# First block-product pair of a gated ConvFFN: weights split ahead of a convolution, second regular pair copied from PSUM and scaled in SBUF

**Profile.** How to read it: one execution, slowest core, us unless ns; L and a number is a source line. 1 busy time by engine, 2 the same in 40 slices (tenths; PEclk the granted TensorE clock), 3 DMA queues, 4 the chain that set the end, 5 groups by cost and what they waited for, 6 DMA issues and landing times.

```text
span 1522.6 us, 28088 instructions
## 1 busy us (share of the span) xinstructions
PE 1380.8 (91%) x12232; PEld 1284.5 (84%) x12232; DVE 912.9 (60%) x1201; ACT 594.5 (39%) x814; POOL 291.3 (19%) x296
## 2 busy tenths in 40 slices
PE   4799999777678988889978999999999999999996
PEld 1699999644467877579867999999999999999996
DVE  2743323457557777752479877777877766343455
ACT  3312212275455453421255444433444434333332
POOL 0000000000022201302415332333333310020123
PEclk7899999899889999999999999999999999999998
DMA  9332111234100002013221311222212237745361
GB/s 344 135 98 70 56 42 50 87 146 161 61 3 3 5 4 68 30 70 126 79 89 47 116 61 66 84 83 84 83 57 70 84 117 254 279 163 175 118 221 68
DMA packets 60345, 150.62 MB, mean 99 GB/s; under 512 B 7144, under 2 KB 29176, under 8 KB 59312
## 3 DMA queue, kind: packets, MB, share of 16 engines
q1 hardware_dynamic: 60224, 148.84, 28.0%
HBM read 124.19 MB, written 23.02 MB: 97 GB/s over the span
## 4 chain that ended last, share of the span: by engine, by line
PE 75%; DVE 14%; ACT 6%; DMA 3%; issue 2%; SPq 1%; DVEq 0%; ACTq 0%
PE ps L711 17%; PE ps L1301 16%; PE ps L1222 16%; PE ps L1232 9%; PE ps L816 4%; DMA raw<-ada 2%; PE ps L1156 2%; PE ps L1125 1%; PE ps L692 1%; DVE Z L2582 1%; ACT S L1393 1%; PE ps L773 1%; SPq L499 1%; PE ps L700 1%; PE ps L1177 1%
## 5 line engine op out<-in xcount | busy, mean ns | idle before, releaser
L711 PE MATMUL ps<-XS,spl 128*128 128x344 f32 x1872 | 296.9, 321 | 7.4 <-DVE XS L2112 7.4
L711 PEld LDWEIGHTS ps<-XS,spl 128*128 128x128 f32 x1872 | 295.6, 189 | 8.2 <-issue 7.1
L1301 PE MATMUL ps<-XS,OPS 128*128 128x344 f32 x1056 | 169.0, 320 | 0.1
L1301 PEld LDWEIGHTS ps<-XS,OPS 128*128 128x128 f32 x1056 | 166.7, 188 | 0.8 <-DVE XS L2642 0.4
L1222 PE MATMUL ps<-XT,OPS 128*128 128x344 f32 x960 | 160.6, 319 | 0.2 <-DVE OPS L2609 0.2
L1232 PE MATMUL ps<-XS,OPS 128*128 128x344 f32 x960 | 158.4, 320 | 0.0
L1232 PEld LDWEIGHTS ps<-XS,OPS 128*128 128x128 f32 x960 | 153.2, 188 | 0.0
L1222 PEld LDWEIGHTS ps<-XT,OPS 128*128 128x128 f32 x960 | 152.5, 188 | 0.5 <-DVE OPS L2609 0.5
L1222 PE MATMUL ps<-XS,OPS 128*128 128x344 f32 x720 | 122.0, 323 | 5.1 <-DVE OPS L2609 5.1
L2105 DVE TENSOR_TENSOR spl<-raw,spl 128x1024 fp32r<-128x1024 f32 x26 | 31.8, 1226 | 154.7 <-ACT spl L1352 154.7
L1222 PEld LDWEIGHTS ps<-XS,OPS 128*128 128x128 f32 x720 | 116.3, 190 | 5.3 <-DVE OPS L2609 5.3
(11 more groups left out here) (373 smaller groups left out, 2243.6 us busy)
## 6 DMA issues: line engine op xcount, KB each, us to landing
raw<-ada SPq DMA_DIRECT2D x48, 512.0 KB, 5.1
raw<-up SPq DMA_DIRECT2D x34, 512.0 KB, 4.4
g_dram<-Z SPq DMA_DIRECT2D x22, 516.0 KB, 6.0
WR<-down SPq DMA_DIRECT2D x22, 512.0 KB, 5.0
WR<-down SPq DMA_DIRECT2D x11, 1024.0 KB, 4.8
raw<-w_in SPq DMA_DIRECT2D x20, 512.0 KB, 3.4
XF<-g_dram SPq DMA_DIRECT2D x28, 344.0 KB, 5.8
GR<-g_dram SPq DMA_DIRECT2D x16, 344.0 KB, 4.5
```

Source lines behind the costliest of these rows:

```text
L711: mm = nc.tensor.matmul(ps[:, 3 * bank_set + t, 0:SL], w[:, a, k * P:(k + 1) * P], x[:, k, b, t * SL:(t + 1) * SL], start=(k == order[0] a ...
L1301: mm = nc.tensor.matmul(ps[:, BANKS[x], 0:SL], w, v, start=(p == 0 and f == 0 and term == 0), stop=(p == PAIRS - 1 and f == 1 and term == 2))
```

**Starting point.**

| quantity | value |
|---|---|
| median of 3 runs | 1527.28 us |
| the profiled execution, its own time | 1524.38 us |
| its span | 1522.6 us |
| TensorE busy (PE) | 1380.8 us, 91% |
| VectorE busy | 912.9 us, 60% |
| ScalarE busy | 594.5 us, 39% |
| GpSimd busy | 291.3 us, 19% |
| TensorE waits listed between 860 and 1523 us | none |
| last regular product (L711 MATMUL, 144 of them) | 809.15 to 831.92 us |
| last low part of the token operands (VectorE L2602) | ends at 831.52 us |
| `conv(1, FC)`: two taps, tail copy, samples (VectorE) | 831.45 to 834.45 us |
| `conv(0, 1)`, the same work | 840.93 to 845.80 us |
| `conv(1, FC + 1)`, the same work | 846.28 to 849.28 us |

**Computes.**

```python
def _conv_ffn(h, conv_prev, P):
    T = h.shape[1]
    u = h @ P['ffn_w_up']
    ext = jnp.concatenate([conv_prev.astype(u.dtype), u], axis=1)
    z = P['ffn_conv_b']
    for j in range(CONV_WIDTH):          # CONV_WIDTH = 3
        z = z + ext[:, j:j + T] * P['ffn_conv_w'][j]
    za, zb = jnp.split(z, 2, axis=-1)
    return (jax.nn.silu(za) * zb) @ P['ffn_w_down'], ext[:, T:]
```

**Patch.** ScalarE copies job 3 from PSUM to `U[:, 0]` right behind `silu(0)`, splits B1 and T12, copies job 4 to `U[:, 1]` once `conv(1, FC)` has read the old contents, splits B2, and scales both halves from SBUF into `Z` after the gate store and the gate product. VectorE makes the low parts of B1 and T12 ahead of `conv(1, FC)` and `gated_up(0)`, and that of B2 behind them. Both convolutions of pair 1 now wait for `z_scaled`, whose counts grow by two for the later pairs.

```diff
+            def copy_up(c, job, bank_set):
+                act.wait_ge(s("ffn_mm"), job)
+                act.wait_ge(s("conv_done"), c + 1)
+                nc.scalar.activation(slices(U[:, c]), three(bank_set), ACT.Copy).then_inc(s("up_out"), 1)
...
             silu(0)
-            for name in WEIGHTS[:3]:
+            copy_up(0, 3, 0)
+            for name in WEIGHTS[:2]:
                 weights_hi(2, name)
+            copy_up(1, 4, 1)
+            weights_hi(2, "B2")
             act.wait_ge(s("g_out"), 16)
-            evac_up(0, 1, 3, 0)
+            act.wait_ge(s("up_out"), 4)
+            scale_z(0, 1)
+            act.wait_ge(s("g_done"), 1)
+            scale_z(1, FC + 1)
...
             for n in range(2, FC):
-                if n == 2:
-                    evac_up(1, FC + 1, 4, 1)
-                else:
+                if n > 2:
                     scale_za(n - 1)
                 block_out(n, "P1", p1[:])
                 weights_hi(n, "T34")
...
+            for name in WEIGHTS[:2]:
+                weights_lo(2, name)
             conv(1, FC, "up_out", 2)
             gated_up(0)
-            for name in WEIGHTS[:3]:
-                weights_lo(2, name)
-            conv(0, 1, "up_out", 3)
+            weights_lo(2, "B2")
+            conv(0, 1, "z_scaled", 1)
...
-                    conv(1, FC + n - 1, "z_scaled", 2 * n - 5)
+                    conv(1, FC + n - 1, "z_scaled", 2 * n - 3)
                 dve.wait_ge(*block_copied(n, "p1"))
                 block_in(n, "P6", u2[:], p1)
                 if n > 2:
-                    conv(0, n - 1, "z_scaled", 2 * n - 4)
+                    conv(0, n - 1, "z_scaled", 2 * n - 2)
                 else:
-                    conv(1, FC + 1, "up_out", 4)
+                    conv(1, FC + 1, "z_scaled", 2)
                 weights_lo(n, "T34")
```

More of the change, by code:

```diff
@@ L2679, in _ @@
             last_block(FC - 1)
-            conv(1, 2 * FC - 1, "z_scaled", 2 * FC - 5)
-            conv(0, FC - 1, "z_scaled", 2 * FC - 4)
+            conv(1, 2 * FC - 1, "z_scaled", 2 * FC - 3)
+            conv(0, FC - 1, "z_scaled", 2 * FC - 2)
             down_low(2)
```

**After the run.** About level: a run takes 0.33% more time than it did.

The changed kernel takes 1532.99 us (median of 20 runs) where the kernel before takes 1527.32 us beside it. The ratio is 1.0033 with a 95% interval of 1.0022 to 1.0044, so it is 3.4 to 6.7 us slower, 5.0 us at the middle.

A forecast was written before the change was run, and what follows sets the result against it. TensorE was taken to bound the kernel. P7 starting 2.6 us later plus 1.5 us of half clock made it 4.1 us slower, 1531.4 us, range 1528.3 to 1533.0.

The forecast's parts named there:

- TensorE works without a wait behind this pair: Whole kernel after 860 us: TensorE waits for nothing, so any shift the first block pair leaves is carried to the end.
- P1 was to start 3.1 us earlier: First block pair: with B1 split early, P1 starts at about 833.9 instead of 836.98 us, a gain that does not last.
- The gate store was to land 3.5 us later: Pair 0's gate product and store follow the delayed first convolution; the store lands at about 842.25 instead of 838.76 us.
- was to start 2.6 us later: First convolution of pair 1, behind the gate store and ScalarE's scaling: starts near 843.5 instead of 840.93 us.
- TensorE was to idle some 6 us ahead of P7: First block pair: TensorE reaches P7 near 846 to 847 us and idles some 6 us until T34 is ready.
- The term behind that, P7 2.6 us late: First block pair: P7 starts near 853.1 instead of 850.47 us, as nothing is removed between conv(0, 1) and T34's end.
- The clock: At P7, after TensorE's idling: the half clock seen at P1 before (3.6 us instead of 2.0) recurs, costing 1.5 us.
- The way to the other side: VectorE reaches T34 before TensorE needs it: 3.1 + 1.5 us stay, giving 1522.7 us; chance of faster 0.08.

**Why the prediction was right.**

The kernel became slower because VectorE's new order moved the last convolution of pair 0, and with it the gate store, both convolutions of pair 1 and the low part of T34 (the weight operand of product P7), behind two weight splits. TensorE got P1, the first product of the first block pair, 3.0 us earlier and P7, the sixth on its list, 2.2 us later; and behind its wait of 5.56 us for P7 it ran at half the clock, which cost another 2.3 us. With T34 alone taken out from behind those convolutions, the next pair (counted at its product R0, from the end of the last regular product) started 5.5 us earlier than in the changed kernel and 1.0 us earlier than before, and the kernel took 0.9984 of the time of before (0.9968 to 1.0001). With the new order alone, without the copies, the next pair started 3.6 us late; with the copies alone, 0.4 us early.

Step by step. I said that TensorE works without a wait behind this pair, so that its delay reaches the end. That held: the changed kernel shows no wait of TensorE behind it either, and the 4.5 us at the next pair are 4.4 us at the end of the span. P1 was to start 3.1 us earlier and did by 3.0 us. The gate store was to land 3.5 us later: ScalarE's work behind it starts 10.37 us after the last regular product where it started at 6.83, which is 3.54 us. The two splits cost more than their own 2.4 us, because VectorE first waits 1.12 us for the high part that ScalarE makes. `conv(0, 1)`, the first convolution of pair 1, was to start 2.6 us later, and started 2.66 us later. TensorE was to idle some 6 us ahead of P7, and idled 5.56 us.

The term behind that, P7 2.6 us late, was a little too large. From the start of `conv(0, 1)` to the end of T34 I expected the same time as before, with GpSimd's sum in the way as before. It took 9.05 us instead of 9.49: the sum began 1.96 us into the convolution instead of 1.26, so that the second tap had begun before it. The two taps of `conv(0, 1)` took 2.60 us instead of 3.63; those of `conv(1, FC + 1)`, which now met GpSimd's next sum, took 3.18 us instead of 2.59. P7 was hence 2.2 us late, not 2.6.

The clock was sized too small. I took the price from P1 in the kernel before, 3.6 us instead of 2.0, and called it 1.5 us. (The 3.6 us run from P1's start to that of the next product, 840.59 us; its row in the timeline lists 3.81.) At P7 it was 1.6 us, but the clock stayed at half into R1, which took 4.5 us instead of 3.8, another 0.7. With unused matmuls in both waits the clock stayed at full, P7 and R1 were back at 2.0 and 3.8 us, and 2.15 us were won though T34 was no earlier. So the loss is 2.2 us by which P7 came later and 2.3 us of half clock, 4.5 us in the trace against 4.1 us forecast. The ratio gives 5.0 us (3.4 to 6.7), which holds both. That the sum came so close is in part luck: one term was 0.4 us too large and the other 0.8 us too small. And the measured median, 1532.99 us, lies at the very top of the stated range, 1528.3 to 1533.0 us.

The way to the other side, T34 ready before TensorE needs it, was priced at 4.6 us of gain: 3.1 us of P1's earlier start and 1.5 us of its clock. Where the split was placed for it, R1, the product behind P7, did start 5.2 us earlier than before, 1.6 us of it because P1 ran at the full clock, which it did not do in the changed kernel. But 4.2 us were given back: the postponed convolutions held back the next pair's first weights, and TensorE waited 2.4 us there and ran one product at half the clock. So VectorE's queue in this stretch has hardly any slack to give; moving an item of it moves the wait.

That GpSimd's sum is what slows VectorE's convolution stands on the rows alone, since no run took a sum away; but the rows of the traces of all seven kernels agree on it, as the last section tells.

**What to carry to other kernels.**

When work is moved ahead in an in-order queue, follow what moves back: here two splits of 1.2 us, and the wait of 1.1 us ahead of them, put in front of a convolution delayed a store, the buffer that it frees, and five products later the operand that TensorE needed. Earning 3 us at the first wait is worth nothing if the next wait on the same queue ends later. Count a wait of TensorE at its length plus what the fallen clock costs behind it, which here doubled the loss, and ask of the next stage whether the engine that was relieved has any slack left.

**What the runs showed of the hardware.**

The granted clock after a short wait is not the same each time. Ahead of P1 TensorE waited 2.0 to 2.1 us in four kernels. In two of these executions the clock fell to half (0.50, 1.2 GHz) and P1 took 3.5 us (the change, and its order alone); in the other two (T34 taken out from behind the convolutions, and the wait for P7 filled with unused matmuls) it stayed at 1.00, 2.4 GHz, and P1 took 2.0 us. With the two waits of 2.4 us and the four of 5.0 to 5.6 us in this stretch it fell each time, once (2.39 us) only a microsecond after the work had begun again. With waits of 0.5 and 0.6 us, where unused matmuls filled the rest, it did not fall. The Trainium skill, "TensorE: Matmul & The Clock Gate", Part 1, says that the default state is throttled, that activity releases the throttle, and that the number of slow matmuls at the start of the work varies from run to run. These traces agree with the first two, with a clock of 0.50 in the five microseconds of work behind the wait of 5.56 us and of 0.95 in the next five; that the fall varies too is what the two outcomes after 2.0 us show. A wait of this length is thus best priced, by these four executions, as a range: 0 to 1.5 us.

VectorE stood still beside GpSimd's sums. A tap of the convolution (128x1023 or 128x1022 elements, one VectorE instruction) that began while GpSimd ran an elementwise instruction ended 1.08 us after that one's end: so did all 23 such taps that the seven traces hold from 800 us on, and they took 1.87 to 2.70 us. The other 593 taps took 1.27 to 1.29 us, also the six during which a sum began; in five of those the sum was the longer instead, 1.56 to 2.01 us where it takes 1.29. The copy of 128x10 elements behind a tap takes 0.17 us by itself and took 1.14 us while a sum ran from 848.15 to 849.93 us in the changed kernel. So which of the two begins first decides who is slowed, and a shift of a microsecond changes the price. The Trainium skill, "GPSIMD Engine Reference", section 1, says that the SBUF interfaces are shared with VectorE, with contention for its instructions with two SBUF inputs or in a 2-port mode. The taps, which read `U` and `Z` from SBUF, agree with that; in which mode the copy runs no trace shows, and no run took a sum away.
